# Eight-core transformer trunk: the order of transposes, gain products and residual updates at the seams between phases

**Profile.** One profiled execution on the slowest core, in us unless ns is written; L12 is line 12 of the kernel. 1 busy time (PEld: TensorE's weight loads), 2 busy tenths in 40 slices (PEclk: granted clock), 3 DMA queues, 4 the chain that ended last, 5 costly groups with the idle time before them and its releaser, 6 DMA issues.

```text
span 717.7 us, 8517 instructions; the slowest of 8 cores (704.1 to 717.7 us)
## 1 busy us (share of the span) xinstructions
PE 697.8 (97%) x3435; PEld 559.8 (78%) x3435; DVE 545.2 (76%) x468; ACT 477.3 (67%) x489; POOL 16.5 (2%) x36
## 2 busy tenths in 40 slices
PE   6999999999999999999999999998899999999996
PEld 5888889887777687788888788886676787788885
DVE  3676667445794466999998799887767579999984
ACT  5955654445773367798776887666666586887772
POOL 0220000000000000000000000000000000000000
PEclk9999999999998789999999999999899799999998
DMA  8999997567597646999999999999999989999950
GB/s 257 347 307 299 337 335 260 212 219 260 155 322 221 195 165 232 321 303 333 331 342 334 320 320 335 341 341 333 305 336 317 339 297 311 294 342 344 337 208 29
DMA packets 30006, 206.93 MB, mean 288 GB/s; under 512 B 3680, under 2 KB 3824, under 8 KB 5888
## 3 DMA queue, kind: packets, MB, share of 16 engines
q1 hardware_dynamic: 27584, 196.46, 81.7%
q0 software_dynamic: 2384, 9.94, 5.4%
HBM read 205.07 MB, written 1.54 MB: 288 GB/s over the span
## 4 chain that ended last, share of the span: by engine, by line
PE 75%; DMA 13%; DVE 8%; ACT 2%; issue 2%; SPq 0%; DVEq 0%
PE ps L312 37%; PE ps L316 18%; DMA raw<-weights 11%; PE ps L325 9%; DVE w_lo L928 4%; DMA hh<-x_halo 1%; PE ps L544 1%; PE ps L391 1%; ACT w_hi L672 1%; PE ps L360 1%; PE ps L542 1%; PE ps L540 1%; PE ps L334 1%; PE ps L573 1%; DVE y_gain L983 1%
## 5 line engine op out<-in xcount | busy, mean ns | idle before, releaser
L928 DVE TENSOR_TENSOR w_lo<-raw,w_hi 128x2048 fp32r<-128x2048 f32 x186 | 421.2, 2287 | 82.6 <-ACT w_hi L672 82.3
L672 ACT CAST w_hi<-raw 128x2048 fp32r<-128x2048 f32 x186 | 352.3, 1913 | 114.1 <-DMA raw<-weights 46.6
L312 PE MATMUL ps<-w_hi,x_hi 128*128 128x512 f32 (+1 forms) x576 | 217.5, 393 | 0.6 <-ACT w_hi L672 0.6
L312 PE MATMUL ps<-w_hi,x_lo 128*128 128x512 f32 (+1 forms) x576 | 212.8, 385 | 0.0
L316 PE MATMUL ps<-w_lo,x_hi 128*128 128x512 f32 (+1 forms) x576 | 147.6, 382 | 1.2 <-DVE w_lo L928 1.2
L312 PEld LDWEIGHTS ps<-w_hi,x_hi 128*128 128x128 f32 x576 | 111.2, 194 | 22.9 <-issue 1.7
L312 PEld LDWEIGHTS ps<-w_hi,x_lo 128*128 128x128 f32 x576 | 112.2, 195 | 19.9
L316 PEld LDWEIGHTS ps<-w_lo,x_hi 128*128 128x128 f32 x576 | 105.3, 193 | 24.2 <-DVE w_lo L928 4.0
L312 PE MATMUL ps<-w_hi,midt_hi 128*128 128x512 f32 x176 | 69.8, 397 | 0.0
L312 PE MATMUL ps<-w_hi,midt_lo_t 128*128 128x512 f32 x176 | 69.4, 395 | 0.0
L316 PE MATMUL ps<-w_lo,midt_hi 128*128 128x512 f32 x176 | 48.1, 395 | 0.0
(11 more groups left out here) (184 smaller groups left out, 532.6 us busy)
## 6 DMA issues: line engine op xcount, KB each, us to landing
raw<-weights SPq DMA_DIRECT2D x186, 1024.0 KB, 14.5
g_row<-g_post POOLq DMA_DIRECT2D x6, 512.0 KB, 10.4
sig<-b_gate POOLq DMA_DIRECT2D x2, 1536.0 KB, 13.2
h<-x_main SPq DMA_DIRECT2D x1, 512.0 KB, 4.7
kx<-k_ext POOLq DMA_DIRECT2D x2, 256.0 KB, 7.8
vx<-v_ext POOLq DMA_DIRECT2D x2, 256.0 KB, 9.5
o_kvp<-kvp POOLq DMA_DIRECT2D x2, 256.0 KB, 6.9
o_y<-h SPq DMA_DIRECT2D x2, 256.0 KB, 2.1
```

What stands on the lines that cost most here:

```text
L312: pe.matmul(out, xs(part, k), column(hi, c, k, cols), start=first and part == 0, stop=False)
L672: act.copy(w_hi[c % NHI][:, 0:n], raw[c % NR][:, 0:n]).then_inc(hi_made, 1)
L928: dve.tensor_tensor(w_lo[c % NR][:, 0:n], raw[c % NR][:, 0:n], w_hi[c % NHI][:, 0:n].bitcast(F32), ALU.subtract).then_inc(lo_made, 1)
```

**Timings so far.**

| | us |
|---|---|
| median of 3 runs | 715.98 |
| lowest, highest run | 714.44, 716.70 |
| profiled execution: span of core 5, the slowest | 717.7 |
| spans of the other cores in it | 704.1 to 711.8 |

**Reference program.**

```python
h = h + 0.5 * rmsnorm(swiglu(rmsnorm(h, g0), f1g, f1u, f1d), g1)    # FFN, inner width 2816
h = h +       rmsnorm(mixer(rmsnorm(h, g2)), g3)                    # pooling, attention, short conv, gates
h = h + 0.5 * rmsnorm(swiglu(rmsnorm(h, g4), f2g, f2u, f2d), g5)
```

**Change tried.** Of the 8 tiles of `h`, four are turned ahead of the first matmul, each to a PSUM bank of its own and counted one by one in `h_turned`; the other four (`turn_rest`) are turned into bank 1 behind the first pass (`x_hi` of tiles 0 to 3) of chunk 0, and counted once. `x_hi_made` is counted by tile instead of by pair. ACT takes tile 4 when all of the last four are turned. DVE makes `x_lo` of tile 4 when all eight `x_hi` are made (`k == KQ` waits for `KD`), as tiles 4 to 7 share a bank. In phase 0 `turn_rest` follows `turn_h` at once. The second half of `y_gain` is made in two quarters: the first ahead of the reciprocal, the second between the updates of pairs 1 and 2. `keep_warm` at a seam has 8 matmuls instead of 10.

```diff
-WARM, FIRST_WARM = 10, (6, 6)
+WARM, FIRST_WARM = 8, (6, 6)
...
-        X_BANKS, XH_BANK = (6, 7, 2, 3), (4, 3)
+        X_PLACE = [(6, 0), (7, 0), (2, 0), (3, 0)] + [(1, i * P) for i in range(4)]
+        XH_BANK, TURNS = (4, 3), 5
...
                 def turn_h(s):
                     if s:
                         keep_warm(WARM)
-                    for pair, b in enumerate(X_BANKS):
-                        if s == 0:
-                            pe.wait_ge(x_in, 16)
-                            pe.wait_ge(ident_loaded, 16)
-                        else:
-                            pe.wait_ge(h_ready, PAIRS * (s - 1) + pair + 1)
-                        for k in range(2):
-                            t = pe.transpose(bank(b, P, k * P), tile_of(h, 2 * pair + k), ident[:, :])
-                        t.then_inc(h_turned, 1)
+                    if s == 0:
+                        pe.wait_ge(x_in, 16)
+                        pe.wait_ge(ident_loaded, 16)
+                    for k in range(KQ):
+                        if s and k % 2 == 0:
+                            pe.wait_ge(h_ready, PAIRS * (s - 1) + k // 2 + 1)
+                        b, at = X_PLACE[k]
+                        pe.transpose(bank(b, P, at), tile_of(h, k), ident[:, :]).then_inc(h_turned, 1)
+
+                def turn_rest(s):
+                    for k in range(KQ, KD):
+                        if s and k % 2 == 0:
+                            pe.wait_ge(h_ready, PAIRS * (s - 1) + k // 2 + 1)
+                        b, at = X_PLACE[k]
+                        t = pe.transpose(bank(b, P, at), tile_of(h, k), ident[:, :])
+                    t.then_inc(h_turned, 1)
...
-                    return lambda part, k: (pe.wait_ge(x_lo_made, KD * s + k0 + k + 1) if part
-                                            else pe.wait_ge(x_hi_made, PAIRS * s + (k0 + k) // 2 + 1))
+                    def seam(part, k):
+                        if s and part and k0 + k == 0:
+                            turn_rest(s)
+                        pe.wait_ge((x_hi_made, x_lo_made)[part], KD * s + k0 + k + 1)
+                    return seam
...
 @@ ScalarE, x_tiles @@
-                    for pair, b in enumerate(X_BANKS):
-                        act.wait_ge(h_turned, PAIRS * s + pair + 1)
-                        for i in range(2):
-                            k = 2 * pair + i
-                            x = act.mul(x_hi[:, k * P:(k + 1) * P], ps[:, b, i * P:(i + 1) * P], g_col(s, k))
-                        x.then_inc(x_hi_made, 1)
+                    for k, (b, at) in enumerate(X_PLACE):
+                        if k <= KQ:
+                            act.wait_ge(h_turned, TURNS * s + k + 1)
+                        act.mul(x_hi[:, k * P:(k + 1) * P], ps[:, b, at:at + P], g_col(s, k)).then_inc(x_hi_made, 1)
...
 @@ VectorE, x_tiles @@
                    for k in range(KD):
-                        dve.wait_ge(x_hi_made, PAIRS * s + k // 2 + 1)
+                        if k <= KQ:
+                            dve.wait_ge(x_hi_made, KD * s + (k + 1 if k < KQ else KD))
...
@@ VectorE, add_y @@
+                    dve.wait_ge(y0_square, p + 1)
+                    dve.tensor_tensor(st(Y_MS + p), st(Y_MS + p), (eps4 if ffn else eps1)[:, :], ALU.add).then_inc(y0_eps, 1)
+                    gain(0, 0, BANK)
+                    dve.wait_ge(y1_square, p + 1)
+                    own(gain(1, 0, BANK // 2))
                     dve.wait_ge(y_root, p + 1)
                     own(dve.reciprocal(st(Y_IV + p), st(Y_RT + p)))
+                    update(0)
+                    update(1)
+                    own(gain(1, BANK // 2, BANK))
+                    update(2)
+                    update(3)
```

More of the change, by code:

```diff
@@ L945, in x_tiles @@
                         cols, g = slice(k * P, (k + 1) * P), PC_G + s * KD + k
-                        dve.wait_ge(x_hi_made, PAIRS * s + k // 2 + 1)
-                        dve.scalar_tensor_tensor(x_lo[:, cols], ps[:, X_BANKS[k // 2], (k % 2) * P:(k % 2 + 1) * P], prm[:, g:g + 1],
+                        b, at = X_PLACE[k]
+                        if k <= KQ:
+                            dve.wait_ge(x_hi_made, KD * s + (k + 1 if k < KQ else KD))
+                        dve.scalar_tensor_tensor(x_lo[:, cols], ps[:, b, at:at + P], prm[:, g:g + 1],
                                                  x_hi[:, cols].bitcast(F32), ALU.mult, ALU.subtract).then_inc(x_lo_made, 1)
@@ L976, in add_y, with gain, update @@
                     dve.wait_ge(g_in, 16 * (p + 1))
[L977 to L984, removed]
+                    def gain(bank, lo, hi):
+                        cols = slice(bank * BANK + lo, bank * BANK + hi)
+                        return dve.tensor_tensor(y_gain[:, cols], ps[:, b + bank, lo:hi], g_row[:, cols], ALU.mult)
+                    def update(pair):
+                        cols = slice(2 * pair * P, 2 * (pair + 1) * P)
+                        dve.scalar_tensor_tensor(h[:, cols], y_gain[:, cols], st(Y_IV + p), h[:, cols], ALU.mult, ALU.add).then_inc(h_ready, 1)
+                    dve.wait_ge(y0_square, p + 1)
[3 more added lines that the diff above has]
+                    own(gain(1, 0, BANK // 2))
                     dve.wait_ge(y_root, p + 1)
                     own(dve.reciprocal(st(Y_IV + p), st(Y_RT + p)))
-                    for pair in range(PAIRS):
-                        cols = slice(2 * pair * P, 2 * (pair + 1) * P)
-                        dve.scalar_tensor_tensor(h[:, cols], y_gain[:, cols], st(Y_IV + p), h[:, cols], ALU.mult, ALU.add).then_inc(h_ready, 1)
+                    update(0)
[3 more added lines that the diff above has]
+                    update(3)
                 def add_yh():
```

**Outcome.** Change in run time: +0.48%.

The changed kernel takes 720.76 us (median of 20 runs), the kernel before 717.35 (20 runs, measured beside it): ratio 1.0048, 95% interval 1.0025 to 1.0071, which is +3.4 us with an interval of +1.8 to +5.1. The forecast was 718.3 against 715.98, +2.35, with 715.0 to 720.8 as range. Three experiments (E9, E10, E11) ran on a chip where, in most executions and with the kernel before too, some cores stood at a granted clock of 0.81 for stretches of up to 160 us: the totals of their slowest cores are not used, and their distances are medians over the cores, of which at most two stood so at any one seam.

The account below looks back on a forecast made before the run. PE, busy 97%, was taken as the bound, with back-to-back loads hiding seams 1/2 to 3/4. Terms 1.2 (seam 0/1), 0 (middle), 0.9 (seam 4/5) and 0.25 (end) sum to +2.35: 715.98 to 718.3 us, range 715.0 to 720.8.

Parts of the forecast that it names:

- Seams 0/1 and 4/5, the terms 1.2 and 0.9: DVE's x_lo of tiles 4 to 7, then w_lo, 1.2 us late: +1.2 at seam 0/1, net +0.9 at 4/5.
- ACT's 0.7: At seam 4/5, ACT gets tile 4 at 618.9 and finishes x_hi 4 to 7 0.7 us later.
- DVE waits for all of them: At seam 4/5, DVE makes x_lo 4 to 7 only after all x_hi 4 to 7: ready 1.2 us later.
- Quarters: In y_gain's second half, 256 columns take 0.45 us; h pairs 0 and 1 0.23 earlier, 2 and 3 0.25 later.
- Middle seams, the term 0: Seams 1/2, 2/3 and 3/4: continuous loads cover all lateness, so 0; without cover up to +2.3 us.
- up to +0.7: Seams 2/3 and 3/4: chunk 2 can come late by ACT's 0.7, up to +0.7 us each before cover.
- the sign that was named: If right, ACT's DMA waits in phases 3 and 4 would be fewer in total; no size given.
- End, the term 0.25: At the kernel's end, the last pair of h and the second store come 0.25 us later: +0.25.
- Clock, upwards: Rival, chance 0.15: the 2.5 us stand at seam 0/1 is followed by a low-clock stretch, +2.9, 721.2 us.
- The early start kept: Rival, chance 0.07: PE holds its 0.45 at seams 0/1 and 4/5, less 0.25 at the end: -0.65, 715.3 us.
- The middle not covered: Rival, chance 0.06: the 2.3 us of seams 1/2 to 3/4 counts, 720.6 us.
- The clock, downwards: Rival, chance 0.12: the slowest core is spared one low-clock stretch in a mixer, -2.9, 715.4 us.

Follow-up runs that it names:

- E9: Changed kernel with E4's DVE order, w_lo and w_hi of chunk 2 moved ahead, y_gain whole in the last phase; distances 13.64 at seam 0/1, 12.78 at 4/5.
- E10: Kernel before with 24 more warm-up matmuls at seam 1/2 alone; distance there +4.89 us.
- E11: Kernel before with the halo's product on DVE made twice at seam 0/1 (1.22 us); distance there 16.09, +0.92.
- E4: Changed kernel with DVE's gap before x_lo 4 filled by w_lo of chunk 1 or the halo's sum, ACT's halo square ahead of a w_hi; ratio 0.9986.
- E8: Changed kernel with tiles 6 and 7 turned into bank 6 and counted separately from 4 and 5; ratio 1.0020.
- E5: Kernel before with only y_gain's second half made in quarters; ratio 1.0007.
- E2: Changed kernel with all eight transposes ahead of the first matmul, the last four still sharing bank 1 and one count; ratio 0.9994.
- E1: Changed kernel with y_gain's second half whole again, ahead of the reciprocal; ratio 1.0052.
- E6: Kernel before with 12 more warm-up matmuls at seam 1/2 alone; ratio 1.0023.
- E3: Changed kernel with nine matmuls that compute nothing ahead of PE's wait for w_lo of chunk 2 at seam 0/1; ratio 1.0045.
- E12: E9 with DVE's w_lo of chunk 2 also ahead of the reciprocal in phases 2, 3 and 5; 715.76 against 716.46 us, ratio 0.9984.
- E7: Kernel before with 12 more warm-up matmuls at seam 4/5 alone; ratio 1.0030.

**Why the prediction was right, and where it missed.**

**Seams 0/1 and 4/5, the terms 1.2 and 0.9: right,** in size and mechanism. DVE late by 1.28, its w_lo behind it, a stand of 2.42 at 0/1 (forecast 2.5) and of 1.35 at 4/5 (forecast 1.35), distances +1.28 and +0.94. E11 shows for 0/1 that DVE sets the pace. E4 shows that taking the wait out of DVE's list ends the loss at 0/1 and for chunk 1 at 4/5; 0.42 of it stays at chunk 2 of 4/5. One cause within the term was lumped: the forecast put DVE's lateness down to the place of the transposes, to ACT's 0.7 and to the inserted quarter. E8 shows that 0.73 comes with the shared bank and its single count, E5 that 0.09 to 0.21 comes with the quarter. It was in the sum, as "DVE waits for all of them", but was not costed by itself, and so E2 missed.

**Quarters: right, slightly too dear.** 0.41 to 0.43 against 0.45. The Trainium skill, page "VectorE: DVE Perf Modes", section "TRN2 errata", gave 0.42 by (N + 151)/0.96, and the trace agrees. The Trainium skill, page "Perfetto Trace Analysis", section "Optimizing Scalar/DVE Operations", says that breaking instructions up may let work finish sooner: at the seams of the changed kernel the trace agrees (E1, 0.26), where the first half releases PE; in the old order (E5) the same split costs 0.09 to 0.21, since the last pair of h is what DVE's list waits for.

**Middle seams, the term 0: it holds for the change's size, but the reason given does not hold in general.** The distances grew by 1.34 in all (1.00 and 0.34), close to the +0.9 and "up to +0.7" of the text, and E1 against E4 shows a difference of 1.33 at seam 1/2 covered by chunk 127. But the prediction took the loads to be back to back from 290 on and the seams behind that to be free. At seam 1/2 (chunk 59 is at 293 to 301) the queue is still short: chunk 69 lands only 7.0 behind the w_lo pass of chunk 59, and a longer delay of PE lets the queue run dry. E6's 2.17 moved the landings by 1.6 to 1.9, E10's 4.89 by 3.2 to 4.2. ACT's waits for landings in 402:505 and 505:615 fell from 31 to 20 on core 5, the sign that was named; E11, with nothing changed in the middle, has 12 on core 3 and 23 on core 5, so the sign doesn't tell.

**End, the term 0.25: right in sign, too large.** 0.16 (E1 without the quarter: none).

**Clock, upwards: this step was wrong.** It was a rival with a chance of 0.15, the forecast having no clock in it; it happened on seven of eight cores, the slowest among them. Its price was set too high as well: 2.9 was one stretch of the mixer, 1.6 is what E3 gives back here (twice that on core 3 alone, 16.57). The sum with it is 3.98 against 2.35, the measurement 3.4, and the runs don't settle how much of the 1.6 the slowest core still has at the end (E3, without the stretch, has the same total ratio; the mean core of E1 has it). The number of the forecast lies in the interval by its lower part only, and that is in part luck: a term of 1.6 is missing from it, and only the width of the interval hides that. The 720.76 itself is 0.04 under the top of the range, because the kernel before came out at 717.35 in this measurement instead of 715.98.

**The early start kept** is excluded by the waits at both seams. **The middle not covered** is not excluded by the pads, which show it at larger delays; against it stand E1 and E4, and the sum with clock and middle, 5.32, above the interval. **The clock, downwards,** has nothing for it: the slowest core's mean clock is 0.972 after against 0.969, no stretch spared that the total shows.

**What to carry to other kernels.**

Before moving work of one engine forward, read the lists of the engines that feed the next step: what counts is when the last item is made on the engine that has more work queued behind it (here DVE's x_lo, then w_lo), not when the first matmul can start. Tiles that share a bank and one count come as late as the last of them, for every reader; look at the count before the order. When a wait is filled, name the next late item in each engine's list before building (E4 and E9 each moved the loss one place down), and see whether the saved time is above what a measurement can tell. To test whether loads cover a delay, read when the chunks land, and against a run on the same chip: a wait that is gone can be the chip's doing, and a queue that looks full can still be short.

**What the runs showed of the hardware.**

How long PE stands at seam 0/1 goes with how many cores have a stretch at 1.2 GHz right behind it:

```
PE's stand, us          kernels                         cores with the stretch, of 8
none                    E9, E12                         0, 0
0.46 to 0.50            E4                              0
0.73 to 0.85            before, E5, E6, E7, E10         0 each
1.50                    E2                              1
1.68                    E8                              1
1.76                    E11                             3
2.42                    changed, E1                     7, 6
2.42, filled to 0.37    E3                              0
```

I had expected this only near the 4.9 us of seam 3/4. One stretch costs 1.5 to 1.6 us here (13.48 to between 14.98 and 15.09), in one case 3.1. Work that computes nothing in the stand keeps the clock up at that place. Why the cores differ at the same stand stays open; the mixers' stretches, which move a core's time by several us from one execution to the next, were not explained either, and hide effects of this size in the total.

There is a third level. On the chip of E9 to E11 pairs of cores stood at a granted clock of 0.81 while PE was busy all the time, core 4 of E11 for 160 us; here 140 of them:

```profile
40.00:180.00 140.00, 140.00 (x593) 117.46 (x592) 77.29 (x58) 63.51 (x58) 4.21 (x8) 0.81 0.73 239
```

It reached chunk 35 at 206.8 us, the cores without it at 185.4 to 187.6.
